# Moving the projection's matmul parts within the sliding-window attention of a hybrid decoder layer

## What was changed

Only the order of steps changes; every instruction stays. The ten items of three panels (nine parts, then the last take) are put after other items of each attention, by one list for the first attention of a block and another for the others.

```diff
     "keys": (0, 2, 3, 5),
-    "pair": (0, 1, 3, 4, 4, 6, 6, 8, 10, 12),
+    "pair 0": (0, 1, 3, 4, 4, 6, 8, 10, 11, 12),
+    "pair": (0, 1, 3, 4, 6, 8, 10, 12, 13, 14),
...
-        attention = weave(attention, panels(("hg_v", h), ("hg_g", h), ("sw_q", h) if h < NEXT else ("sw_k", h)), PLACES["pair"])
+        attention = weave(attention, panels(("hg_v", h), ("hg_g", h), ("sw_q", h) if h < NEXT else ("sw_k", h)), PLACES["pair" if h > 1 else "pair 0"])
         attention = weave(attention, gates(h)[2:], PLACES["gates"])
```

## The program it belongs to

```python
hn = rms_norm(h, norm1_g[l])
proj = hn @ w_in[l]                                  # 2048 x 1024 @ 1024 x 2816
hq, hf, hi, hg, sq, sk, sv = jnp.split(proj, split_points, axis=-1)
y_hg = hgrn2_group(hq, hf, hi, hg, lb_all[l], hg_norm_g[l])
y_sw = swa_group(sq, sk, sv, positions, sw_q_norm_g[l], sw_k_norm_g[l], sw_sinks[l])
mix = jnp.concatenate([y_hg, y_sw], axis=-1).astype(h.dtype) @ w_out[l]
...
def swa_group(...):                                  # 128 queries see 256 keys
    s = jnp.einsum('bnqhgd,bnkhd->bnhgqk', qb, kw) * (SW_HEAD_DIM ** -0.5)
    s = jnp.where(valid[None, :, None, None], s, -jnp.inf)
    m = jnp.maximum(jnp.max(s, axis=-1, keepdims=True), sink)
    p = jnp.exp(s - m)
    denom = jnp.sum(p, axis=-1, keepdims=True) + jnp.exp(sink - m)
    o = jnp.einsum('bnhgqk,bnkhd->bnqhgd', p / denom, vw)
```

## Baseline

| | before |
|---|---|
| median of 3 runs | 2661.06 us (2658.98 to 2664.81) |
| profiled execution, its own time | 2658.54 us |
| its span | 2656.7 us |
| TensorE busy | 2548.2 us (96%) |
| VectorE busy | 1731.6 us (65%) |
| ScalarE busy | 1142.4 us (43%) |
| GpSimd busy | 901.1 us (34%) |
| mean granted TensorE clock | 0.992 |
| value products of the attention, first and last start | 140.4 and 949.1 us |

### Its profile

One profiled execution on the slowest core, in us unless ns is written; L12 is line 12 of the kernel. 1 busy time (PEld: TensorE's weight loads), 2 busy tenths in 40 slices (PEclk: granted clock), 3 DMA queues, 4 the chain that ended last, 5 costly groups with the idle time before them and its releaser, 6 DMA issues.

```text
span 2656.7 us, 39316 instructions
## 1 busy us (share of the span) xinstructions
PE 2548.2 (96%) x13654; PEld 2054.7 (77%) x13654; DVE 1731.6 (65%) x3010; ACT 1142.4 (43%) x2171; POOL 901.1 (34%) x1018
## 2 busy tenths in 40 slices
PE   7998999999999999989998999999999999999999
PEld 5776777777777777868776888888888888888887
DVE  6678568657756746565656776787666354556665
ACT  5465455555555545644655322342223233322331
POOL 1333100000000046346424766747666222222222
PEclk9999999999999999999999999999999999999999
DMA  4432433343243243164224244323334953445664
GB/s 183 145 112 96 170 103 112 129 144 104 94 179 120 84 187 118 56 230 175 72 90 164 95 147 167 127 96 116 107 129 165 307 172 103 143 131 145 212 184 145
DMA packets 184509, 369.17 MB, mean 139 GB/s; under 512 B 13168, under 2 KB 79088, under 8 KB 181616
## 3 DMA queue, kind: packets, MB, share of 16 engines
q1 hardware_dynamic: 179152, 357.08, 40.3%
q10 hardware_dynamic: 5152, 9.51, 1.0%
HBM read 286.71 MB, written 79.82 MB: 138 GB/s over the span
## 4 chain that ended last, share of the span: by engine, by line
PE 69%; DVE 10%; issue 7%; POOL 5%; ACT 5%; DMA 2%; ACTq 0%; DVEq 0%; SPq 0%; POOLq 0%
PE bank L3260 8%; PE bank L3258 8%; PE bank L3262 8%; PE bank L1567 5%; PE bank L1557 5%; PE bank L1560 5%; PE bank L3238 4%; PE bank L3235 4%; PE bank L3234 4%; PE bank L2188 3%; PE bank L2183 3%; PE bank L2184 3%; POOL m_xlo L2727 2%; POOL wlo L2727 2%; PE bank L1640 2%
## 5 line engine op out<-in xcount | busy, mean ns | idle before, releaser
L478 POOL TENSOR_TENSOR wlo<-raw,whi 128x256 fp32r<-128x256 f32 x372 | 322.7, 899 | 1088.6 <-ACT whi L1162 620.9
L1557 PE MATMUL bank<-hi,whi 128*128 128x512 f32 x704 | 292.2, 415 | 1.6 <-ACT whi L1158 1.6
L1560 PE MATMUL bank<-lo,whi 128*128 128x512 f32 x704 | 278.1, 395 | 5.4 <-DVE lo L1311 5.4
L3262 PE MATMUL bank<-hi,wlo 128*128 128x512 f32 x896 | 275.8, 389 | 0.0
L3258 PE MATMUL bank<-hi,whi 128*128 128x512 f32 x896 | 275.8, 389 | 0.0
L3260 PE MATMUL bank<-lo,whi 128*128 128x512 f32 x896 | 275.8, 389 | 0.0
L3050 DVE TENSOR_TENSOR lo<-h,hi 128x1024 fp32r<-128x1024 f32 x80 | 124.9, 1562 | 172.4 <-ACT hi L2814 172.4
L2745 POOL TENSOR_TENSOR wlo<-h,whi 128x256 fp32r<-128x256 f32 x160 | 128.5, 824 | 297.5 <-ACT whi L2806 297.5
L2183 PE MATMUL bank<-hi,whi 128*128 128x512 f32 x504 | 207.6, 412 | 10.7 <-DVE h L2076 6.4
L2184 PE MATMUL bank<-lo,whi 128*128 128x512 f32 x504 | 196.9, 391 | 0.0
L3262 PEld LDWEIGHTS bank<-hi,wlo 128*128 128x128 f32 x896 | 168.2, 188 | 34.9
(11 more groups left out here) (395 smaller groups left out, 5693.7 us busy)
## 6 DMA issues: line engine op xcount, KB each, us to landing
h<-hidden_scratch SPq DMA_DIRECT2D x96, 512.0 KB, 4.3
raw<-w_mix SPq DMA_DIRECT2D x88, 512.0 KB, 4.0
raw<-w_cross SPq DMA_DIRECT2D x64, 512.0 KB, 3.3
raw<-w_mlp SPq DMA_DIRECT2D x64, 512.0 KB, 4.6
wlo<-mixer_lows_scratch SPq DMA_DIRECT2D x60, 512.0 KB, 3.5
hidden_scratch<-hT SPq DMA_DIRECT2D x116, 256.0 KB, 2.0
h<-w_mlp SPq DMA_DIRECT2D x112, 256.0 KB, 3.0
mixer_lows_scratch<-wlo SPq DMA_DIRECT2D x22, 512.0 KB, 2.9
```

Of the source, the lines that this page charges most:

```text
L478: last = pool.tensor_tensor(wlo[:, i, cols], raw[:, i, cols], whi[:, i, cols].bitcast(F32), ALU.subtract)
L1557: pe.matmul(out, w, hi[:, k, :], start=k == 0, stop=False)
L1560: pe.matmul(out, w, lo[:, k, :], start=False, stop=False)
L3262: last = pe.matmul(down_bank(i)[:], wl[:, cols], xh[:, i % 2, :], start=False, stop=K == KD - 1)
```

## Measured

Run time went up by 1.3%.

With the new places the kernel takes 2693.69 us (median of 4 runs, 2693.18 to 2698.3), against 2660.02 us before: a ratio of 1.0127, 95% interval 1.0115 to 1.0139. That is about 34 us more, and outside the range given.

What follows compares the result with a forecast made beforehand. The mixer was taken as bound by TensorE, in fixed order and idle only where inputs are late. Gains 10 + 3 less losses 4 and 1 gave 8 us less, 2653 us, range 2643 to 2664.

Steps and rivals of the forecast that it cites:

- The gain at the value product: Value product after each attention's last turn: one part in between hides the copy's wait in 15 of 16 attentions, about 10 us less.
- 3 us back at the third and fourth turn: Part now between these turns where none stood: 3 us less, of 4.8 and 1.8 us waited for copy and scale.
- 4 us for the borders between more and shorter groups of parts: TensorE, about two more groups per attention: weight load idles some 0.3 us at a border, 4 us more in all.
- 1 us for the earlier second turn: Second to fourth attentions: scale done at 11.5 us, TensorE there at about 12.5; 1 us loss for late occasions.
- The strongest way to slower: Norm's end waits for ScalarE's root; second turn some 2 us late in 11 attentions, 22 us lost, 2674 us; slower overall 0.16.

## Review

### Why the prediction was wrong

The forecast was 8 us faster (2653 us, from 2643 to 2664); the kernel became 34 us slower, 2693.69 us against 2660.02 us.

**The main cause.** TensorE comes about 3.6 us earlier to the second transpose group (the "turn") of an attention, and what that turn needs comes no earlier. In nine of the twelve attentions that have the norm's end in them (VectorE's last steps of the norm of the head before) it then stands still for 2.1 to 6.3 us. Two things brought this about. The change took two parts of matmuls, about 2 us each, from ahead of the second turn. And it left VectorE's chain to that turn's scale as long as it was: one join of 1.1 us (`spans_join`, a step of the next head's gates) no longer stands ahead of the scale, but, since the gates are placed by count, another moved from ahead of the norm's end, where it filled time in which VectorE waited for a root, to behind it. In the third attention of the third block the scale ends 15.45 us after the first scores in both kernels, while TensorE comes at 13.1 us instead of 16.8 us. Behind the scale, ScalarE's copy of the first turn, which stands after the next exponential, takes about 1.0 us more. The turns' waits rose from 6.6 to 35.7 us, 22.0 us of them before the scale is done, and TensorE's time at half clock from about 43 to 92 us. With the join alone put back, and TensorE's order left as changed, the kernel took 2671.01 us: 22.7 of the 33.7 us. With the join alone moved behind the norm's end in the kernel before, it took 2669.62 against 2661.61 us. So the missing parts cost 11 us with the join ahead, the join's place costs 8 us with the parts there, and both together cost 34 us: each used up the other's slack.

**The gain at the value product was right.** The forecast said that a part between the last turn and its value product hides 15 waits of 0.7 us, about 10 us. They went from 11.0 to 0.7 us.

**3 us back at the third and fourth turn: wrong.** Before the change, turns waited 4.8 us for the copy and 1.8 us for the scale, and the forecast counted on 3 us of that. The 4.8 us were 1.7 us at one second turn in the first block and 3.1 us in the very last attention, which has no panels and whose order is not touched; the 1.8 us for the scale were at two third turns of the first block. None was at a fourth turn. After the change the third turns wait longer, 6.0 us instead of 3.3 us, six of them for 0.5 us each. I had read the sum of a row without looking at where its three waits were.

**4 us for the borders between more and shorter groups of parts: about right.** In the fourth attention the time without waits went from 22.8 - 0.7 = 22.1 us to 24.0 - 1.5 = 22.5 us (with the join put back), 0.4 us for two groups more, or 4 to 5 us over eleven attentions. In the first attention no such cost is seen: 22.1 - 0.7 = 21.4 us before, 21.3 us after.

**1 us for the earlier second turn: this step failed.** The forecast had VectorE's scale for that turn done 11.5 us after the first scores and TensorE there at 12.5 us, so it put 1 us for the times when the turn is late. The nine late second turns waited 29.0 us. In the third attention of the third block TensorE was there after 13.1 us, and the turn could start only after 16.5 us. Of the 5 us from 11.5 to 16.5, 2.4 us came because VectorE ended the first scale at 7.8 us and not at 5.4 us: the 5.4 us were read in a first attention, while here VectorE begins its scores late, behind steps of the gates. 1.5 us came because the second scale followed 7.6 us after the first and not about 6 us: in between the norm's end waited 1.76 us for its root. The last 1.0 us was the copy: the sum followed the scale but not the copy of the turn before, whose place in ScalarE's order is behind the next exponential. The scale's 7.8 and 15.45 us stand alike in the trace of the kernel before, in this same attention. The strongest way to slower named in the forecast, a norm's end that waits for the root and a second turn 2 us late in 11 attentions for a time of 2674 us, was this mechanism in the main. It had the root's wait and not the late first scale or the copy's place, counted one join less as relief where another took its place, and had no price for the clock. A chance of 0.16 for slower was far too low for a margin of 1 us in a sum with four terms from another attention.

**The clock was left out.** A wait does not only cost itself. In the third attention of the third block a wait of 3.4 us was followed by matmuls that start 0.43 us apart instead of 0.23 us for the rest of that part; the attention lost 5.3 us in all. In the last attention of the last block, where every engine has the same steps in the same order in both kernels, the clock went from 1.00 to 0.78 and the time from 17.15 to 21.10 us, with TensorE idle for no longer (3.8 and 3.6 us). So the clock alone took 3.95 us there. Over the 16 attentions, which lost 37.7 us, the waits of turns and value products grew by 36.4 - 17.6 = 18.8 us and the time at half clock from 3.4 to 46.9 us; the other 18.9 us are for that and the borders. With about 4 us for the borders (above), some 15 us are left for the clock, an estimate. The 24 later executions of the kernel before agree with it: the three at a clock of 0.993 took 2656.5 us on average and the three at 0.988 took 2665.4 us, so about 27 us more at half clock went with 9 us more. Their mean clock is 0.9905, or about 50 us at half; the 43 us are those of the profiled execution. No run changed the clock alone by intent. The Trainium skill ("TensorE: Matmul & The Clock Gate", section "HAM oscillation — how this bites in real kernels") describes idle gaps after which the next matmuls run at half rate. The trace agrees in five of the nine late second turns (waits of 2.1 to 6.3 us); the attentions with the other four (3.0 us, and three times 2.1 us) show a clock of 1.00 throughout.

### What to carry to other kernels

Before moving work off the time ahead of a wait, follow everything that the waiting step needs through every engine's own program order. Here that was a scale on VectorE behind the norm's end, 2.4 us too late, and then a copy behind ScalarE's exponential, 1.0 us more. When such an input is ready can be read in the same place of the kernel before: 15.4 us, for a turn that was moved to 13 us. Where steps are woven in by count, a change in one list moves the others; compare each engine's order before and after, not only that of the engine meant. Take slack from the stage and the occurrence where the change acts, and look at where the waits of a row are before counting on any of them.

### What the runs showed of the hardware that was not expected

Waits of a few microseconds can come with a lower clock, which may cost nearly as much again: from before to after the half-clock time rose from 43 to 92 us, and the two kernels whose turns wait longest (35.7 and 53.8 us) have the lowest mean granted clock (0.983 and 0.981). The other six, with 3.3 to 23.0 us of waits, lie between 0.988 and 0.992, no further apart than executions of one kernel (0.988 to 0.993 for the kernel before). A lower clock can also outlast the waits and fall on work that did not change: 3.95 us in an attention of 17.15 us. A VectorE step put into time in which the engine waits anyway is nearly free: the join's 1.1 us reduced the idle time ahead of the norm's end from 1.76 to 0.66 us.
